# Transposed inputs, the row norm applied at eviction, and an opening by slices in a hybrid decoder layer on 8 cores

### What is the reference?

```python
h = rms_norm(x, norm_in)                      # x: (1024, 1024) float32
proj = h @ w_in                               # all projections from one matrix
(qa, ka, va, za, qi, ki, wi, qb, fb, ib, gb, qc, zc, gates) = split(proj)
# A: indexer scores -> causal top-256 -> attention over the chosen keys, SiLU gate
score = einsum('bths,bth->bts', relu(einsum('bthd,bsd->bths', qi, ki)), wi) * IDX_SCALE
# B: gated linear recurrence, computed in closed form for the core's own tokens
f = lb + (1 - lb) * sigmoid(fb);  S_t = diag(f_t) S_{t-1} + (1 - f_t) outer i_t
# C: cross-attention into 256 memory tokens
kc, vc = split(rms_norm(mem, norm_mem) @ w_mem_kv)
ys = einsum('bsnc,ncd->bsnd', [oa, ob, oc], w_branch)
out = x + (sum_n sigmoid(gates_n) * ys_n) @ w_out
```

### What does the change do?

The host passes x also as `in_xt` (8 slices of 128 channels by 1,024 tokens) and memory as `in_memt`, and the gains as columns. A slice of transposed x is multiplied by the gain of its channel while it is split (ScalarE the high part, VectorE the low one), and is read by the projections without its row norm. The rows themselves are still loaded, for their squares alone, and the reciprocal norm is applied where a projection is evicted: as a per-partition scalar where tokens lie on partitions, and by `rms_row`, the norms spread over all partitions by eight small matmuls, where they lie along the free axis. Two all-token jobs, `ki` and `fb` 0, open the projection slice by slice, as slices come; `ki` is gathered in the two banks of `px[0]`. The keep gates have four buffers `bb` instead of two, the suffix sums of the tails are one scan instead of six additions per head, and the mask of absent tiles is added with the first index head. Order, fills, lags and the shares of the splitting engines are laid out anew.

```diff
+OPENING = [("ki", 0), ("fb", 0)]
+LOADS = [("w", 1), ("xt", 1), ("gains",), ("xt", 3), ("w", 0), ("xt", 0), ("xt", 2), ("w", 3), ("rows", 2), ("w", 2),
+         ("rows", 0), ("xt", 4), ("rows", 1), ("xt", 5), ("memt",), ("params",), ("xt", 6), ("w", 5), ("rows", 3),
+         ("w", 4), ("xt", 7), ("w", 6)]
...
-        ("rows", 0), ("mask", 0), ("rows", 1), ("rows", 2), ("rows", 3), ("job", "qc", 0), ("mask", 1), ("rows", 4),
-        ("job", "kc", 0), ("job", "kc", 1), ("rows", 5), ("rows", 6), ("rows", 7), ("job", "vc", 0), ("rows", 8),
-        ("job", "vc", 1), ("mask", 2), ("rows", 9), ("bounds",), ("job", "qi", 0), ("cturn",), ("mask", 3),
...
+        ("begin", 0), ("begin", 1), ("xk", 0), ("xk", 1), ("xk", 2), ("rows", 0), ("xk", 3), ("rows", 1),
+        ("rows", 2), ("xk", 4), ("memsplit",), ("xk", 5), ("rows", 3), ("xk", 6), ("rms", 0), ("xk", 7), ("rows", 4),
+        ("bounds",), ("rows", 5), ("rows", 6), ("rows", 7), ("job", "qc", 0), ("job", "kc", 0), ("rows", 8),
+        ("rows", 9), ("rms", 1), ("job", "kc", 1), ("job", "vc", 0), ("job", "ki", 0), ("job", "wi", 0),
...
+            def high_rows(k):
+
+                act.wait_ge(sem("gains_in"), 16)
+                act.wait_ge(sem(f"xt_in{k}"), 16)
+                act.activation(h_hi[:, k, :], h_raw[:, k, :], ACT.Copy, scale=gains[:, k:k + 1]).then_inc(sem("h_hi"), 1)
...
+            def low_rows(k):
+
+                dve.wait_ge(sem("h_hi"), k + 1)
+                dve.scalar_tensor_tensor(out=h_lo[:, k, :], in0=h_raw[:, k, :], scalar=gains[:, k:k + 1],
+                                         in1=h_hi[:, k, :].bitcast(F32), op0=ALU.mult, op1=ALU.subtract).then_inc(sem("h_lo"), 1)
...
+                dve.wait_ge(sem("rms_spread"), 1)
+                dve.tensor_copy(rms_row[:], px[1][:]).then_inc(sem("rms_row"), 1)
...
                 elif kind == "fb":
-                    dve.wait_ge(*read("fb", n))
                     if n >= 2:
-                        dve.wait_ge(sem("b_kd"), n - 1)
-                    src = bb[n % 2]
-                    dve.tensor_scalar(k_own[:, n * P:(n + 1) * P], src[:, PAST:S], neg_oml[:, n:n + 1], oml[:, n:n + 1],
-                                      ALU.mult, ALU.add)
...
+                    dve.tensor_tensor(bb[n][:], ps, rms_row[:], ALU.mult).then_inc(done, 1)
...
-                turn(px[a % 2], xt[a % XRING], KT).then_inc(sem("h_turned"), 1)
...
+            def opening(k):
+
+                for i, job in enumerate(OPENING):
+                    c = USES[JOB[job]][0]
+                    o, w = slot(*job), slice(k * P, (k + 1) * P)
+                    pe.wait_ge(sem("h_hi"), k + 1)
+                    pe.wait_ge(*high_part(c))
+                    for half in HALVES:
+                        pe.matmul(o[:, half], hi_part(c, w), h_hi[:, k, half], start=k == 0, stop=False)
+                    pe.wait_ge(*low_part(c))
+                    for half in HALVES:
+                        pe.matmul(o[:, half], lo_part(c, w), h_hi[:, k, half], start=False, stop=False)
+                    pe.wait_ge(sem("h_lo"), k + 1)
+                    for half in HALVES:
+                        last = pe.matmul(o[:, half], hi_part(c, w), h_lo[:, k, half], start=False, stop=k == KT - 1)
+                    if k == KT - 1:
+                        last.then_inc(sem("proj_done"), 1)
+
+            def spread_rms():
+
+                pe.wait_ge(sem("ident"), 1)
+                pe.wait_ge(sem("rms"), 2)
+                for t in range(NT):
+                    last = pe.matmul(px[1][:, t * P:(t + 1) * P], rms[:, t:t + 1].broadcast_to([P, P]), ident[:],
+                                     start=True, stop=True)
+                last.then_inc(sem("rms_spread"), 1)
...
+            def first_warm():
+
+                pe.wait_ge(sem("ident"), 1)
+                src = ident[:].bitcast(BF16)
+                for _ in range(WARM.get(("begin", 0), 0)):
+                    pe.matmul(px[1][:, 0:2 * P], src[:, 0:P], src, start=True, stop=True)
```

### What does the profiler show before the change?

The page is one execution under the profiler, slowest core; times in us unless marked ns, Lnnn a source line. Parts: engine busy times, 40 slices in busy tenths (PEclk is TensorE's granted clock), DMA queues, the critical chain, the costliest instruction groups (busy, mean ns, idle before and its releaser), DMA issues.

```text
span 456.0 us, 6091 instructions; the slowest of 8 cores (447.1 to 456.0 us)
## 1 busy us (share of the span) xinstructions
PE 423.7 (93%) x2378; PEld 359.9 (79%) x2378; DVE 333.8 (73%) x426; ACT 220.3 (48%) x288; POOL 158.3 (35%) x119
## 2 busy tenths in 40 slices
PE   7677979999999999999999999999999999978896
PEld 3456857888888899999999998987767878757654
DVE  3777688543757998899998999797458747884641
ACT  2785773264557973332247033223375464793200
POOL 2292600458012025343162178373202345208020
PEclk9999997999999999999999999999999999995699
DMA  7977781150142160120842381451251180991001
GB/s 204 304 229 257 213 273 47 68 163 0 48 170 87 54 198 3 20 74 1 258 137 67 95 261 32 169 185 46 77 202 47 26 296 2 296 328 45 22 1 46
DMA packets 16782, 57.59 MB, mean 126 GB/s; under 512 B 1905, under 2 KB 1905, under 8 KB 16753
## 3 DMA queue, kind: packets, MB, share of 16 engines
q1 hardware_dynamic: 16754, 57.21, 39.3%
HBM read 56.67 MB, written 0.52 MB: 125 GB/s over the span
## 4 chain that ended last, share of the span: by engine, by line
PE 73%; DVE 12%; DMA 7%; ACT 4%; issue 2%; SPq 2%; DVEq 0%; ACTq 0%
PE pj L1264 20%; PE pj L1266 19%; PE pj L1265 19%; DMA raw<-in_w 5%; PE px L1409 3%; DMA h_raw<-in_w 2%; PE px L1631 2%; DVE w_lo L951 2%; PE px L1456 2%; PE px L1586 1%; DVE score L1000 1%; DVE m L999 1%; DVE w_hi L945 1%; DVE xt L927 1%; DVE k_low L1229 1%
## 5 line engine op out<-in xcount | busy, mean ns | idle before, releaser
L598 POOL TENSOR_TENSOR w_lo<-raw,w_hi 128x1024 fp32r<-128x1024 f32 x43 | 111.5, 2612 | 180.6 <-DVE w_hi L945 137.9
L1264 PE MATMUL pj<-w_hi,h_hi 128*128 128x256 f32 (+1 forms) x358 | 116.0, 324 | 6.1 <-DVE h_lo L935 4.5
L1265 PE MATMUL pj<-w_lo,h_hi 128*128 128x256 f32 (+1 forms) x358 | 113.4, 317 | 0.0
L1266 PE MATMUL pj<-w_hi,h_lo 128*128 128x256 f32 (+1 forms) x358 | 113.3, 317 | 0.0
L1264 PEld LDWEIGHTS pj<-w_hi,h_hi 128*128 128x128 f32 x358 | 68.9, 192 | 11.7 <-issue 5.1
L951 DVE TENSOR_TENSOR w_lo<-raw,w_hi 128x1024 fp32r<-128x1024 f32 x48 | 66.3, 1397 | 10.7 <-ACT w_hi L706 9.8
L1266 PEld LDWEIGHTS pj<-w_hi,h_lo 128*128 128x128 f32 x358 | 68.8, 192 | 4.4
L1265 PEld LDWEIGHTS pj<-w_lo,h_hi 128*128 128x128 f32 x358 | 68.9, 192 | 4.0 <-issue 0.2
L706 ACT ACTIVATE w_hi<-raw 128x1024 fp32r<-128x1024 f32 x51 | 52.5, 1056 | 37.6 <-DMA raw<-in_w 34.1
L1264 PE MATMUL pj<-h_hi,w_hi 128*128 128x512 f32 x144 | 58.0, 402 | 0.2 <-issue 0.2
L1266 PE MATMUL pj<-h_hi,w_lo 128*128 128x512 f32 x144 | 56.6, 393 | 0.0
(11 more groups left out here) (259 smaller groups left out, 691.5 us busy)
## 6 DMA issues: line engine op xcount, KB each, us to landing
raw<-in_w SPq DMA_DIRECT2D x91, 512.0 KB, 5.5
xt<-in_x SPq DMA_DIRECT2D x8, 512.0 KB, 5.7
h_raw<-in_w SPq DMA_DIRECT2D x6, 512.0 KB, 7.7
xt<-in_mem SPq DMA_DIRECT2D x2, 512.0 KB, 11.0
xo<-in_x SPq DMA_DIRECT2D x1, 512.0 KB, 3.4
out<-xo SPq DMA_DIRECT2D x2, 256.0 KB, 2.1
params<-in_params SPq DMA_DIRECT2D x1, 42.5 KB, 12.7
gains<-in_gains SPq DMA_DIRECT2D x1, 8.0 KB
```

The lines of the kernel that those rows point to most:

```text
L598: pool.tensor_tensor(lo_of(c), raw_of(c), hi_of(c).bitcast(F32), ALU.subtract).then_inc(sem("w_lo_pool"), 1)
L1264: pe.matmul(o, a_hi, b_hi, start=first, stop=False)
L1265: pe.matmul(o, a_hi, b_lo, start=False, stop=False)
L1266: return pe.matmul(o, a_lo, b_hi, start=False, stop=last)
```

### How fast was the old version?

| | before |
|---|---|
| time, median of 3 runs | 456.51 us (455.26 to 456.79) |
| span of the profiled execution, slowest core | 456.0 us |
| spans of the 8 cores | 447.1 to 456.0 us |
| TensorE busy | 423.7 us (93%) |
| VectorE busy | 333.8 us (73%) |
| ScalarE busy | 220.3 us (48%) |
| GpSimd busy | 158.3 us (35%) |
| HBM read | 56.67 MB |

### What happened to the run time?

Run time went up by 12.5%.

| | before | after |
|---|---|---|
| time, median of 4 runs each | 456.37 us | 514.72 us |
| ratio | | 1.125 (95% interval 1.120 to 1.130) |
| span of the profiled execution | 456.0 us (core 1) | 510.8 us (core 6) |
| TensorE busy | 423.7 us | 445.0 us |
| VectorE busy | 333.8 us | 366.0 us |

The change makes the kernel 12.5% slower. They are against runs of the kernel before made beside the kernel in question; the median of these was 456.4 to 457.7 us, and 465.96 us beside the last three kernels of the experiments.

A forecast was written before the change was run, and what follows sets the result against it. TensorE was taken to bound the kernel nearly throughout, except up to 75 us. That stretch becomes 13.2 + 39.4 + 1.1 + 3 = 56.7 us, 18.3 us less, carried to the end: 438 us, range 428 to 449.

The forecast's parts named there:

- The new opening starts projection at 13.2 us: Opening: five transfers land near 12 us, 1.0 us for the high part, then projection starts at 13.2 us.
- the landing: Opening: the five transfers land near 12 us, at 155 GB/s for 7 us and 301 GB/s behind it.
- the 2.6 MB of five transfers: Opening: the first slice of transposed x is the sixth transfer, needing five transfers of 512 KB, 2.6 MB.
- The high part itself: Opening: 1.0 us for the high part between the landing and the start of projection.
- Two all-token jobs give TensorE about 40 us of work: Opening: two jobs on eight slices give about 40 us from two weight chunks, more than the remaining loads take.
- The stretch up to 75 us gets 18.3 us shorter: First 75 us: 13.2 + 39.4 + 1.1 + 3 = 56.7 us instead of 75, 18.3 us less.
- Behind it TensorE works without gaps, so the gain should carry to the end: Behind the first 75 us: TensorE works without gaps, so the 18.3 us gain should reach the end.
- nine evictions of 1.2 us more, ten scalings less: VectorE: gets some 1.2 us for each of nine all-token evictions and loses the scaling of ten rows.
- The strongest way to the other side is a starved TensorE, 460 us: Later stretches: the new order starves TensorE by over 20 us, kernel takes 460 us; chance of slower 0.05.

The follow-up runs named there:

- the last three kernels of the experiments: Kernel before with GpSimd's low-part subtractions cut: 0.995; changed kernel with constants instead of them: 1.041; changed kernel with old layout behind the opening and the cut: 1.061.

### Why was the prediction wrong?

The forecast was 438 us in a range of 428 to 449, with 0.92 for faster; the kernel took 514.72 us against 456.37, 12.5% more. The main cause of the measured outcome: under the new layout VectorE and GpSimd collide. With GpSimd's 57 subtractions for low parts cut to 32 columns the changed kernel takes 469.76 us, 45 of the 58 us less, while the kernel before with the same cut stays where it was (ratio 0.995, 0.984 to 1.007). With the subtractions replaced by constants that keep GpSimd busy for even longer (214.7 us against 193.5) but read nothing, it takes 479.18 us, so that some 35 us are due to the collision itself and not to the time that GpSimd needs.

- "The new opening starts projection at 13.2 us." It started at 15.7 us, after 7.7 us of waiting for the first high part. The term that was undersized is the landing: ScalarE waited for its slice until 14.51 us, where the sum has some 12.2, though the transfers ran faster than the rates that were used (171 GB/s up to 7 us and 331 behind it, against 155 and 301). By 14.5 us these rates have moved 3.7 MB by an estimate (171 GB/s for 7 us and 331 GB/s for 7.5 us) and not the 2.6 MB of five transfers, so that more was in flight beside them than the sum allows for. The high part itself took 1.1 us, as forecast.
- "Two all-token jobs give TensorE about 40 us of work." They took from 15.7 to 43.0 us, 27 us. The 40 us come out as 96 matmuls of 512 columns at some 0.4 us, which is how long the traces show one. But one overlaps with the next: they start 0.227 us apart at full clock, and 0.43 us at half clock, which was granted from 13.2 to 23.5 us. This term was mis-sized, but not harmful.
- "The stretch up to 75 us gets 18.3 us shorter." Right in kind and nearly in size. Counted in projection matmuls of 512 columns, the kernel before has started 226 at 100 us; the changed kernel has by about 84 us (230 at 85 us, 276 at 100), 16 us earlier.
- "Behind it TensorE works without gaps, so the gain should carry to the end." This is the step that failed. The gain was gone before 200 us: the changed kernel is 50 matmuls of 512 columns ahead at 100 us, 81 behind at 200 us and 138 behind at 300 us. The step took TensorE's 99% busy share as a property of the kernel, where it was one of its layout: VectorE was busy for 92.1 of the 100 us from 200 to 300 us before the change, and had nothing to spare. The change lays out anew which engine splits which weight chunk, and when. Its effect on VectorE was priced by counting operations at their old durations (nine evictions of 1.2 us more, ten scalings less), and that count was about even. What it missed is the durations, and that GpSimd makes 57 low parts instead of 44: with GpSimd's subtractions cut short the changed kernel's VectorE is busy 298.4 us (the kernel before with the same cut: 316.2), and with them 366.0 (before: 333.8).
- "The strongest way to the other side is a starved TensorE, 460 us." The way was the right one in that TensorE is starved later, and its price was too low by 55 us. That GpSimd would lengthen VectorE's work was not part of it. It was given 5%.

How the collisions come about. While GpSimd makes the low part of a chunk (a subtraction of two inputs in SBUF, 2.4 us at the shortest and 2.7 us in the mean), VectorE operations of certain kinds last longer: a cast of 0.69 us up to 2.9 us, a subtraction of 1.22 us up to 3.4 us. Those that no subtraction of GpSimd overlaps last at most 0.695 and 1.228 us. VectorE's MAX8 and MATCH_REPLACE of the top-k stay at 1.2 us, beside GpSimd's subtractions too. Summed over VectorE's groups of instructions, the mean less the shortest times their number, this lengthening is 20 us before and 70 us after. The new layout brings it, and not the new parts: with the new order and shares on the kernel before, the lengthening rises from 20 to 69 us and the time to 552.65 us. Neither the shares alone nor the order alone are to blame: the changed kernel with only the shares of before takes 522.14 us (lengthening 41 us), with only the order of before 518.01 us (52 us), with both 489.02 us (30 us). As the first of these is slower than the changed kernel with less lengthening, the sum does not set the time by itself; it matters where it falls.

The Trainium skill, page "SBUF — State Buffer", section "Who interferes with whom", says that VectorE and GpSimd share one pair of SBUF ports as an exclusive lock: a VectorE instruction with two SBUF inputs contends with a GpSimd one that reads SBUF and not with one that only writes it, while a cast or copy in a two-port mode contends with either. This case's traces agree: while GpSimd only wrote constants, VectorE's two-input subtractions took at most 1.228 us, and its casts still up to 1.55 us, against 3.4 and 2.9 us beside GpSimd's subtractions.

Where it hurts is where VectorE is on the path. The keys of the last pair of heads need five VectorE operations. In the changed kernel GpSimd makes seven low parts beside them (449 to 470 us), the three casts of weight chunks before them and the first four of the five last about 2 us more each, and TensorE waits 13.5 us for the result. In the kernel before, the same operations run with GpSimd idle. From 200 to 300 us VectorE is busy for 95 of 100 us in the changed kernel, with top-k and lengthened splits together. How the 45 us divide over such places was not measured.

What stays open is the last 12 us. With GpSimd's subtractions cut the changed kernel is still at 1.027 of the kernel before, though its opening is ahead. In matmuls of 512 columns it is 38 ahead of the kernel before at 100 us, 50 behind at 200 us and 36 behind at 400 us, where the changed kernel without the cut is 81 and 129 behind; so much of the lag before 200 us is not collisions, and they cost most behind it. From 150 to 200 us its TensorE starts 120 matmuls of 512 columns of projection against 189 before; it idles for 10 of the 50 us, and its granted clock is 0.86 against 1.00. The last of the four decayed keys of the gated recurrence starts at 187.6 us there, against 171.4 us before, and TensorE can't go more than four PSUM banks ahead of the projections that wait for these keys. That this is what starves TensorE is argued from the order and not shown. That TensorE's own advance holds up this chain was tried and fell: with fewer projection steps ahead of the memory branch and the index steps the kernel took 524.41 us, and these keys started at 212.6 us. The new parts under the old order and shares take 489.02 us (1.071 of the kernel before, and 1.061 with GpSimd's subtractions cut, with overlapping intervals). They fall behind the kernel before by 109 matmuls of 512 columns before 200 us, in part in waits for weight chunks (12.9 us). Whether the new parts cost this by themselves, or the order that was taken over doesn't fit the new opening, was not told apart.

### What carries over to other kernels?

A gain at the start is worth what the layout behind it can pass on; where a second engine is over 90% busy, ask what the change does to that engine's durations, not to its count of operations. When work moves between VectorE and GpSimd, or its time does, compare the shortest, median and longest duration of the same operation in both traces: a cast with a median of 0.69 us and a longest of 2.9 us does the same work each time, and waits for the rest. It is worth trying, though no run here did, to put GpSimd's operations with SBUF inputs beside VectorE work that is not lengthened (here the top-k), and away from short chains of casts and two-input operations that TensorE waits for.

### What did the runs show of the hardware?

- A cast on VectorE of 0.69 us lasts up to 2.89 us beside a GpSimd subtraction (2.4 us at the shortest), over four times as long; MAX8 over 1,024 columns keeps 1.204 to 1.231 us in the same kernel, the ten beside such a subtraction included.
- GpSimd's constants (0.95 to 1.50 us each) lengthen VectorE's casts up to 1.55 us and its two-input subtractions not at all (1.207 to 1.228 us).
- In the traces a matmul of 512 columns is shown with some 0.39 us where the next one starts 0.227 us later. For sums over a stretch the starts are to be used.
